# Every second gate/up tile of a two-block FFN encoder layer as seven block products

## What was changed

Tiles 4, 6, 8, 10, 12 and 14 of both blocks are computed by one level of Strassen's algorithm (in Winograd's form) over 2 x 2 blocks: the inputs in two halves of 512, the outputs gate and up, the tokens in two halves. Seven products of 4 x 3 matmuls each, over half the tokens, take the place of eight. ScalarE and VectorE now also form four sums of token blocks once a block (add_tokens) and four sums of weight blocks a tile (weight_sums), split these too, and put the products together (p1_copy, product_sum, seven_gate, seven_hidden). Tiles 5, 7, ... 15 stay as they were and are interleaved with the seven-product tiles: four products, the gate half of the next tile, three products, the up half. For chunks 3 to 15 and hidden tiles 2 to 15 the largest absolute value is replaced by ScalarE's sum of absolute values (weight_sum, hidden_sum), and the power of two of the scale of activations is lowered from 14 to 12. The loops over tiles 2 to 15 are written out in another order on TensorE, ScalarE and VectorE. The loads into the stage buffers, which wait for w_ready, are unchanged.

The core of the diff (add_tokens, tokens_lo, sum_hi, semaphores and the helpers that count them are left out):

```diff
 SUMS = {1: 0, 2: KD, 3: KD + N_SUM + KD - 1 - FULL[2]}
+SEVEN_TOP = 12
+SEVEN_AT = [4, 6, 8, 10, 12, 14]
+N_SEVEN = len(SEVEN_AT)
+PAIR_END = SEVEN_AT[-1] + 2
+SUMMED_FROM = 3
+B11, B21, B22, T1, T3, T2, T4 = range(7)
+X11, X12, X22, S1, S2, S3, S4 = range(7)
+SEVEN_PRODUCTS = ((B11, X11, 0, True), (T2, S2, 1, True), (T1, S1, 2, True), (T3, S3, 3, True),
+                  (B21, X12, 0, False), (B22, S4, 2, False), (T4, X22, 3, False))
+P1_DONE, P6_DONE, P5_DONE, P7_DONE, P2_DONE, P3_DONE, P4_DONE = range(1, 8)
...
+        t_sum = part("arena", [P, 4, 4 * P])
+        t_split = part("arena", [P, 4 * 4 * P]).bitcast(F16).rearrange("p (q i n) -> p q i n", q=2, i=4)
+        sum_out = part("arena", [P, GU_COLS // 2]).bitcast(F16)
+        hid_out = part("arena", [P, T // 2]).bitcast(F16)
+        s_sum = big[:, 2 * KD * T:3 * KD * T].rearrange("p (i k t) -> p i k t", i=4, k=4)[:, :, :, :]
+        s_split = X[:, :, :].rearrange("p k t -> p (k t)").bitcast(F16).rearrange("p (q i k t) -> p q i k t", q=2, i=4, k=4)
+        c_tmp = tmp_b[:, :, :].rearrange("p a (h c) -> p (a h) c", h=2)
+        C12, C22, C21, U2 = range(4)
         x_tok = X[:, :, :].rearrange("p k t -> p (k t)")[:, 0:N_TOK * D_MODEL].rearrange("p (i d) -> p i d", i=N_TOK)
...
+            def seven_weights(slot, i, part, k):
+                if i >= T1:
+                    return t_split[:, part, i - T1, k * P:(k + 1) * P]
+                at = {B11: 0, B21: 4, B22: KD + 4}[i] + k
+                return wsp[:, slot, part, at * P:(at + 1) * P]
+            def seven_tokens(f, i, part, k):
+                if i >= S1:
+                    return s_split[:, part, i - S1, k, 0:ln_width(2 * f)]
+                return xs[:, part, (0 if i == X11 else 4) + k, token_half(2 * f, 1 if i == X22 else 0)]
+            def seven_product(f, m, n):
+                w, x, bank, fresh = SEVEN_PRODUCTS[n]
+                for k in range(4):
+                    for wp, xp in PRODUCTS:
+                        mm = nc.tensor.matmul(PS[:, 4 * (m % 2) + bank, 0:ln_width(2 * f)], seven_weights((GU[f] + m) % 2, w, wp, k),
+                                              seven_tokens(f, x, xp, k), start=fresh and k == 0 and wp + xp == 0,
+                                              stop=k == 3 and xp == 1, skip_group_check=not fresh)
+                mm.then_inc(seven_done, 1)
+            def seven_first(f, m):
+                g = seven(f, m)
+                pe.wait_ge(first_ready, 3 * g + 2)
+                pe.wait_ge(hid_done, KF * f + m + 1)
+                seven_product(f, m, 0)
+                if m == SEVEN_AT[0]:
+                    pe.wait_ge(s_ready2, 4 * f + 2)
+                seven_product(f, m, 1)
+                seven_product(f, m, 2)
+                if m == SEVEN_AT[0]:
+                    pe.wait_ge(s_ready2, 4 * f + 3)
+                seven_product(f, m, 3)
+            def seven_second(f, m):
+                g = seven(f, m)
+                pe.wait_ge(w_ready, GU[f] + m + 1)
+                pe.wait_ge(p1_out, g + 1)
+                seven_product(f, m, 4)
+                if m == SEVEN_AT[0]:
+                    pe.wait_ge(s_ready2, 4 * f + 4)
+                pe.wait_ge(seven_sum, 4 * g + 2)
+                seven_product(f, m, 5)
+                pe.wait_ge(t4_ready, g + 1)
+                pe.wait_ge(seven_sum, 4 * g + 3)
+                seven_product(f, m, 6)
+            def gu_part(f, m, g):
+                s = m % 2
+                if g == 0:
+                    pe.wait_ge(first_ready, 3 * seven(f, m - 1) + 3)
+                    pe.wait_ge(hid_done, KF * f + m + 1)
+                else:
+                    pe.wait_ge(w_ready, GU[f] + m + 1)
+                for k in range(KD):
+                    for wp, xp in PRODUCTS:
+                        w = wsp[:, (GU[f] + m) % 2, wp, (g * KD + k) * P:(g * KD + k + 1) * P]
+                        for h in [None] if f else range(2):
+                            if h is None:
+                                dst, x = acc(1, 4 * s + 2 * g), tokens(1, xs[:, xp, k, :])
+                            else:
+                                dst, x = acc_half(f, 4 * s + 2 * g, h), xs[:, xp, k, token_half(2 * f, h)]
+                            mm = nc.tensor.matmul(dst, w, x, start=k == 0 and wp + xp == 0, stop=k == KD - 1 and xp == 1)
+                mm.then_inc(gu_ready if g else gate_part, 1)
             def down_tile(f, q, h=None, between=None):
...
@@ -669,9 +797,15 @@
                     gu_half(1, 0, (KD, lambda: square_sums(2, 1)))
                     gu_half(0, 1, None)
                     gu_half(1, 1, None)
-                with pe.Fori(0, (N_GU - 2) // 2) as i:
-                    for t in range(2):
-                        gu_tile(GU[f] + 2 + t + 2 * i, (GU[f] + t) % 2, 2 * i + 2 + t, t, f)
+                for m in range(2, SEVEN_AT[0]):
+                    gu_tile(GU[f] + m, (GU[f] + m) % 2, m, m % 2, f)
+                for m in SEVEN_AT:
+                    seven_first(f, m)
+                    gu_part(f, m + 1, 0)
+                    seven_second(f, m)
+                    gu_part(f, m + 1, 1)
+                for m in range(PAIR_END, KF):
+                    gu_tile(GU[f] + m, (GU[f] + m) % 2, m, m % 2, f)
...
+            def weight_sum(f, m):
+                c = GU[f] + m
+                slot = c % 2
+                act.wait_ge(w_loaded[slot], 32 * (c // 2) + 32)
+                act.wait_ge(w_sum, sums_through(c) - 1)
+                nc.scalar.activation(sum_out[:, :], stage[:, slot, 0:GU_COLS], ACT.Abs, accum_out=cmax[:, slot:slot + 1]).then_inc(w_sum, 1)
+            def hidden_sum(f, m):
+                act.wait_ge(hid_done, 2 + KF * f + m + 1)
+                x = hid[:, m + 2, ln_cols(2 * f)]
+                act.wait_ge(h_max, (KF + 2) * f + m)
+                nc.scalar.activation(hid_out[:, 0:x.shape[1]], x, ACT.Abs, accum_out=hmax[:, m:m + 1]).then_inc(h_max, 1)
...
+            def first_hi(f, m):
+                c, g = GU[f] + m, seven(f, m)
+                slot = c % 2
+                scale = wscale[:, slot:slot + 1]
+                act.wait_ge(w_scale, 4 * c + 3)
+                if m > SEVEN_AT[0]:
+                    act.wait_ge(seven_done, N_PROD * (g - 1) + P7_DONE)
+                nc.scalar.activation(wsp[:, slot, 0, 0:4 * P], stage[:, slot, 0:4 * P], ACT.Copy, scale=scale).then_inc(t_hi, 1)
+                act.wait_ge(t_done, 3 * g + 2)
+                nc.scalar.activation(t_split[:, 0, 0:3, :], t_sum[:, 0:3, :], ACT.Copy, scale=scale).then_inc(t_hi, 1)
+            def quarters(ap):
+                return ap.rearrange("p (g h n) -> p g h n", g=2, h=2)[:, :, 1, :]
+            def second_hi(f, m):
+                c, g = GU[f] + m, seven(f, m)
+                slot = c % 2
+                scale = wscale[:, slot:slot + 1]
+                if m > SEVEN_AT[0]:
+                    act.wait_ge(seven_done, N_PROD * (g - 1) + P4_DONE)
+                act.wait_ge(t_done, 3 * g + 3)
+                nc.scalar.activation(t_split[:, 0, 3, :], t_sum[:, 3, :], ACT.Copy, scale=scale).then_inc(t4_hi, 1)
+                nc.scalar.activation(quarters(wsp[:, slot, 0, 0:GU_COLS]), quarters(stage[:, slot, 0:GU_COLS]), ACT.Copy,
+                                     scale=scale).then_inc(w_hi, 1)
+            def gate_hi(f, m):
+                c = GU[f] + m
+                slot = c % 2
+                act.wait_ge(w_scale, 4 * c + 3)
+                if m - 1 > SEVEN_AT[0]:
+                    act.wait_ge(gate_part, seven(f, m - 1))
+                nc.scalar.activation(wsp[:, slot, 0, 0:KD * P], stage[:, slot, 0:KD * P], ACT.Copy,
+                                     scale=wscale[:, slot:slot + 1]).then_inc(t_hi, 1)
+            def up_hi(f, m):
+                slot = (GU[f] + m) % 2
+                nc.scalar.activation(wsp[:, slot, 0, KD * P:GU_COLS], stage[:, slot, KD * P:GU_COLS], ACT.Copy,
+                                     scale=wscale[:, slot:slot + 1]).then_inc(w_hi, 1)
+            def p1_copy(f, m):
+                g, w = seven(f, m), ln_width(2 * f)
+                act.wait_ge(seven_done, N_PROD * g + P1_DONE)
+                nc.scalar.activation(c_tmp[:, U2, 0:w], PS[:, 4 * (m % 2), 0:w], ACT.Copy).then_inc(p1_out, 1)
+            def seven_gate(f, m, h):
+                c, g, w = GU[f] + m, seven(f, m), ln_width(2 * f)
+                if h == 0:
+                    act.wait_ge(seven_done, N_PROD * g + P2_DONE)
+                    act.wait_ge(out_scale, c + 1)
+                    src = PS[:, 4 * (m % 2), 0:w]
+                else:
+                    act.wait_ge(seven_sum, 4 * g + 4)
+                    src = c_tmp[:, C21, 0:w]
+                nc.scalar.activation(by_half(f, tmp_a[:, m % 2, :])[:, h, :], src, ACT.Silu,
+                                     scale=oscale[:, c % 2:c % 2 + 1]).then_inc(seven_silu, 1)
...
             def ffn(f):
                 for m in range(2):
@@ -1181,11 +1390,41 @@
                     if m:
```

(231 more changed lines are left out.)

11 lines of the change are left out of this document (9 added, 2 removed).

## What the kernel has to compute

```python
def swiglu(h, w_gate, w_up, w_down):
    return (jax.nn.silu(h @ w_gate) * (h @ w_up)) @ w_down
...
    h = LN(alpha*h + 0.5*SwiGLU_1(h))
    h = LN(alpha*h + W_out [ windowed-GQA group || bidirectional-GLA group ](h W_in))
    h = LN(alpha*h + 0.5*SwiGLU_2(h))
```

## The kernel as it stood

| | |
|---|---|
| Time, median of 3 runs | 1051.06 us (1049.87 to 1052.55) |
| The profiled execution: its span | 1049.0 us |
| PE busy | 985.6 us, 94% |
| DVE busy | 738.5 us, 70% |
| ACT busy | 391.7 us, 37% |
| Gate/up matmuls (L593), share of the chain that ended last | 34% |

### Its profile

How to read it: one execution, slowest core, us unless ns; L and a number is a source line. 1 busy time by engine, 2 the same in 40 slices (tenths; PEclk the granted TensorE clock), 3 DMA queues, 4 the chain that set the end, 5 groups by cost and what they waited for, 6 DMA issues and landing times.

```text
span 1049.0 us, 17124 instructions
## 1 busy us (share of the span) xinstructions
PE 985.6 (94%) x6987; PEld 679.3 (65%) x6987; DVE 738.5 (70%) x1262; ACT 391.7 (37%) x531; POOL 43.7 (4%) x96
## 2 busy tenths in 40 slices
PE   2999999999999999999996889899999999999995
PEld 1788888888788886875564436674444444434584
DVE  6766565678887766776657887876666667889544
ACT  5422222233432245763325652552222224342214
POOL 0000000000011000000000010000000000011000
PEclk9999999999999999999998989999999999999999
DMA  5222322223334300121111003112323232334002
GB/s 208 88 104 80 120 80 104 96 80 127 134 112 156 122 1 1 56 66 61 61 41 42 1 9 112 42 67 95 120 80 120 80 120 80 137 106 170 30 1 81
DMA packets 24967, 88.87 MB, mean 85 GB/s; under 512 B 3035, under 2 KB 5427, under 8 KB 24915
## 3 DMA queue, kind: packets, MB, share of 16 engines
q1 hardware_dynamic: 23904, 87.17, 23.5%
q10 hardware_dynamic: 1011, 0.99, 0.3%
HBM read 86.05 MB, written 2.10 MB: 84 GB/s over the span
## 4 chain that ended last, share of the span: by engine, by line
PE 66%; DVE 21%; ACT 7%; issue 3%; DMA 2%; POOL 0%; SPq 0%; ACTq 0%; DVEq 0%
PE PS L593 34%; PE PS L637 8%; PE PS L726 6%; DVE cmax L1576 5%; PE PS L639 4%; DVE wsp L1598 4%; PE PS L642 3%; ACT wsp L1168 2%; PE PS L700 1%; DVE big L1712 1%; ACT H L1162 1%; PE PS L1006 1%; PE PS L849 1%; PE PS L657 1%; PE PS L968 1%
## 5 line engine op out<-in xcount | busy, mean ns | idle before, releaser
L593 PE MATMUL PS<-xs,wsp 128*128 128x264 f16 (+1 forms) x3072 | 448.6, 309 | 5.6 <-DVE wsp L1598 3.8
L593 PEld LDWEIGHTS PS<-xs,wsp 128*128 128x128 f16 x3072 | 299.7, 98 | 153.6 <-issue 4.6
L1168 ACT ACTIVATE wsp<-stage,wscale 128x2048 f16<-128x2048 f32 (+2 forms) x58 | 118.9, 2049 | 227.6 <-DVE wscale L1562 205.8
L1576 DVE TENSOR_REDUCE cmax<-stage 128x1 f32<-128x2048 f32 (+2 forms) x73 | 179.7, 2462 | 9.1 <-DMA stage<-in_w_out 3.6
L1598 DVE SCALAR_TENSOR_TENSOR wsp<-stage,wscale,wsp 128x2048 f16<-128x2048 f32 (+2 forms) x58 | 139.7, 2409 | 62.7 <-ACT wsp L1168 62.7
L637 PE MATMUL PS<-big,arena 128*128 128x264 f16 (+1 forms) x792 | 89.4, 275 | 0.0
L637 PEld LDWEIGHTS PS<-big,arena 128*128 128x128 f16 x792 | 77.4, 98 | 11.6
L1175 ACT ACTIVATE tmp_a<-PS,oscale 128x528 f32<-128x528 f32 (+1 forms) x44 | 30.5, 694 | 136.5 <-PE PS L593 133.9
L1610 DVE SCALAR_TENSOR_TENSOR big<-PS,oscale,tmp_a 128x528 f32 (+3 forms) x44 | 33.4, 758 | 66.3 <-ACT tmp_a L1175 66.2
L2317 POOL PARTITION_ALL_REDUCE call<-cmax x73 | 40.4, 553 | 914.0 <-DVE cmax L1576 914.0
L642 PE MATMUL PS<-big,wsp 128*128 128x264 f16 x660 | 75.1, 276 | 1.9 <-DVE big L1712 1.3
(11 more groups left out here) (233 smaller groups left out, 952.8 us busy)
## 6 DMA issues: line engine op xcount, KB each, us to landing
stage<-in_gate SPq DMA_DIRECT2D x44, 512.0 KB, 3.7
stage<-in_up SPq DMA_DIRECT2D x44, 512.0 KB, 4.5
stage<-in_down SPq DMA_DIRECT2D x32, 704.0 KB, 5.3
stage<-in_w_in SPq DMA_DIRECT2D x16, 512.0 KB, 4.2
stage<-in_w_out SPq DMA_DIRECT2D x8, 512.0 KB, 4.3
X<-in_x SPq DMA_DIRECT2D x4, 512.0 KB, 6.4
out_T<-H SPq DMA_DIRECT2D x16, 128.0 KB, 1.7
stage<-in_w_in SPq DMA_DIRECT2D x2, 576.0 KB, 4.8
```

Source lines behind the costliest of these rows:

```text
L593: return nc.tensor.matmul(dst, w, x, start=k == 0 and wp + xp == 0, stop=k == KD - 1 and xp == 1)
L1168: nc.scalar.activation(wsp[:, slot, 0, 0:cols], stage[:, slot, 0:cols], ACT.Copy, scale=wscale[:, slot:slot + 1]).then_inc(w_hi, 1)
L1576: nc.vector.tensor_reduce(cmax[:, one], stage[:, slot, 0:cols], AX.X, ALU.max, apply_absolute_value=True).then_inc(w_max, 1)
```

## Timing with the edit

Run time went up by 0.59%.

The kernel with seven products takes 1055.14 us (median of 8 runs, 1050.92 to 1058.13) against 1048.65 us before (8 runs): ratio 1.0059, 95% interval 1.0037 to 1.0080, so it is slower by 0.6%. The profiled execution spans 1052.7 us in place of 1049.0. (A span isn't a time: in every execution with both on record, the time is 1.7 to 1.9 us longer.

The account below looks back on a forecast made before the run. The prediction took a loop through the two stage buffers, about 22.3 us a pair, as the bound: 12.5 us lost, 2.6 back, some 5 for token sums, about 3 off for slack. It forecast 1063 us, 1044 to 1076 for 8 in 10.

Parts of the forecast that it names:

- TensorE alone saves 16 us: Gate/up stages: 84 matmuls replace 96 half-width ones, saving 1.35 and 1.28 us a tile, together 16 us, not expected to arrive.
- A loop through the stage buffers is the new bound: Pairs of tiles: the new ScalarE and VectorE order closes a loop longer than TensorE's new time and the old pairs.
- The loop takes 22.3 us a pair: Low part of one tile to the next pair's: links estimated at 21.7 us plus some 0.6 of handovers, about 22.3.
- The 0.6 us for handovers: Loop through the stage buffers: some 0.6 us a pair added to the 21.7 us of estimated passes and load.
- Five loops in each block cost 12.5 us, less 2.6 for the last pairs and 3 for slack: Pairs of both blocks: 5 x 0.7 plus 5 x 1.8 us lost; last pairs return 2.6, slack at the start about 3.
- Token sums cost some 5 us: Ahead of the pairs: preparing token sums delays tile 3's low part by about 3 us, costing some 5 in both blocks.
- The other side, 1040 us, if TensorE stayed the bound: Shorter loads or sums, or a lasting lead: 16 us less, 5 for preparation; faster by over 0.3% had chance 0.16.

## Afterwards

### Why the prediction had the sign and the mechanism right and the loss too large

The main cause of the measured outcome: the new order of ScalarE and VectorE closes a loop through the two stage buffers (load, weight sums, scale, high parts, the next chunk's absolute sum, all-reduce and scale, gate parts, last product sum, second parts, load again) of 21.3 us a pair in block one and 21.1 us in block two. That is longer than TensorE's work on the new pair, 20.25 and 19.6 us, so most of what TensorE saved came back as waits; and forming the token sums delayed TensorE by another 6.7 us before the first seven-product tile. With loads of a quarter of the size, and nothing else changed, TensorE no longer waited for the loop at all and the kernel took 1044.9 us, ratio 0.996 to the kernel before; with the loads, the absolute sums and the token sums all shortened it took 1034.6 us, ratio 0.988. The saving on TensorE is real, and the change as made loses it to that loop and to the preparation: in the profiled executions the two stages together took 2.9 us more than before. The medians differ by 6.5 us; an estimated 4 of that go with a lower granted clock in the new kernel's executions, and what lowers it is only in part known (the end of this section).

- **TensorE alone saves 16 us: nearly right.** With the loads, the absolute sums and the token sums all shortened the two stages took 14.3 us less than before. The difference is mostly in block two, where a pair of tiles went from 20.72 to 19.6 us and not from 20.5 to 19.2, and in tile 16's wait for its low part (0.3 and 0.5 us).
- **A loop through the stage buffers is the new bound: right**, both in its links and in their order, as the trace of the new kernel shows link by link.
- **The loop takes 22.3 us a pair: this is the step that failed**, a size. Measured were 21.3 us in block one and 21.1 in block two. In one loop read link by link from the trace (20.9 us), the estimates of the weight and product sums were 0.4 us too long and those of the first high parts 0.2. The 0.6 us for handovers, added on top, had nothing to stand for: the passes as estimated, with their fixed part, came to 21.7 us, already more than the loop. So 1.0 and 1.2 us a pair were too much, and over five loops in each block that is 11 us.
- **Five loops in each block cost 12.5 us, less 2.6 for the last pairs and 3 for slack: wrong with it.** In block one the loop, 21.3 us, is still shorter than the old pair, 21.6, and it bound only from the fourth pair on: six pairs, with tile 16's wait, took 4.8 us less than before. In block two, where the old pair was 20.72 us and not the 20.5 that was read from a single tile, they took 1.1 us more. The forecast for the pairs was 6.9 us lost; measured were 3.8 won. With the loop at its measured size the forecast's own sum comes to 0.9 us lost, about level: that it had the sign right is in part luck.
- **Token sums cost some 5 us: a little low.** Tile 3 waited 2.45 us in block one and 2.60 in block two, about the 3 us each that its late low part was forecast to cost. What was not foreseen is the clock: after the wait in block one it stood at 0.50 and the tile lost another 1.65 us. With token sums of 8 columns in place of 264 or 256 these losses went and the kernel took 1045.0 us, ratio 0.996.
- **The other side, 1040 us, if TensorE stayed the bound:** near what the runs with a shortened loop show (1042.9 to 1044.9 us).

The pairs, with tile 16's wait (3.8 won), and the preparation (6.7 lost) make 2.9 us lost in the two stages of the profiled executions, against a forecast of 12. The two profiled executions differ by 3.7 us and the medians by 6.5, since the one of before lies some 2.2 us above its kernel's median and the one of after 0.7 below.

Within either kernel the longer executions are by and large those with the lower mean granted clock. The 22 executions of before that were taken beside the experiments go from 1046.9 us at a clock of 0.990 to 1054.5 us at 0.982, the 8 of after from 1050.9 us at 0.985 to 1058.1 us at 0.977. The median clock is 0.9865 before and 0.9815 after. At 0.985 the kernel before took 1049.6 to 1053.0 us and the one after 1050.9 and 1051.0, so at one clock the two are about level. By the two spreads, 0.9 us for each 0.001, the lower clock goes with some 4 us of what the medians differ by, an estimate. The fall after tile 3's wait is one source: the profiled execution of after had it in block one and was spared it in block two. It isn't the only one, for with token sums of 8 columns, where tile 3 doesn't wait, the median clock was still 0.983. What else lowers it stays open.

### What to carry to other kernels

Fewer matmuls shorten a stage only as far as the chain that feeds it allows: before taking work from the engine that bounds a stage, follow one buffer from its load to its next load, through every engine's order, and compare that sum with the new time of the bounding engine, not with busy shares (VectorE was 70% busy here and still on a loop with no slack). In such a sum count handovers once: a pass priced from rows of whole passes has its fixed part in it, and a period is read over many tiles. And when one link is shortened, look for what the next link now runs beside.

### What the runs showed of the hardware

GpSimd's reduction over the partitions did not finish beside a VectorE pass that reads two operands from SBUF. Started 1.15 us before such a pass of 1.82 us ended, it took 1.36 us and ended 0.2 us after it; with the pass moved behind it, 0.35 us. That alone took back 1.0 of the 1.28 us that a shorter ScalarE pass had given. With the pass moved, TensorE's waits in the pairs of tiles fell from 5.3 to 2.3 us, and the kernel took 1042.9 us in place of 1050.8; but 3.3 us of that lie in stages that the move doesn't touch, and 1.7 in a fall of the clock that didn't happen. The kernel before shows the same reduction within a VectorE pass that reads one operand, 0.35 us, and beside a pass that reads two, 3.18 us, ending 0.2 us after it (timeline):

```profile
142.44 0.69 DVE L1566 TENSOR_REDUCE hmax<-big  x1
142.61 0.35 POOL L2317 PARTITION_ALL_REDUCE call<-cmax  x1 [10.45 <-DVE cmax L1576]
...
292.81 3.14 DVE L1810 SCALAR_TENSOR_TENSOR wsp<-stage,wscale,wsp 128x2816 f16<-128x2816 f32 x1
292.98 3.18 POOL L2317 PARTITION_ALL_REDUCE call<-cmax  x1 [3.98 <-DVE cmax L1576]
```

The Trainium skill, "SBUF — State Buffer", section "SBUF: two separate sides", says that VectorE and GpSimd share a port pair as an exclusive lock held for a whole instruction, and that a VectorE operation with two SBUF inputs, if it starts first, blocks a GpSimd operation that reads SBUF. The traces agree, with 1.36 and 3.18 against 0.35 us.

Waits of 2.4 to 2.6 us on a TensorE that was busy before, at full clock, halved the granted clock for about 3 us after them in six of the eight such waits in the profiled executions (tile 3 of both blocks in four kernels), at a price of 1.4 to 1.7 us each; after the other two the tile ran at full speed. The waits of up to 1.5 us between pairs of block two show none of this: the granted clock there is 1.00 from 731 to 854 us.

ScalarE's pass with an accumulated sum leaves a second instruction of 0.19 us behind it that reads the sum out, ahead of GpSimd's reduction.
